# A decoder layer on eight cores: weights cast by their loads, expert casts spaced out, x four tiles ahead in the first norm loop, copies on ScalarE, diagonal masks added on TensorE

## The diff under test

- The ten HBM-to-HBM weight casts and SyncE's ten loads of their results go. GpSimd issues casting loads straight into SBUF: `w_pu`, `w_au` and the first two gate blocks when the projections end, the other two, `w_o` and `w_pg` when attention ends, `pT` and `w_pp` in gate iteration 17. The tiles `gw`, `etmp` are moved so that the first four fit beside attention; the gain and bias of the first norm, which would lie under one of them, are loaded after gate iteration 15 and no longer at the start.
- Expert casts: 43 in attention, each held until its unit's last exp (`s_a`); 13 in the gates, every second iteration from the seventh; one after each of the first ten tiles of the norm loop. The loads of the experts 0 and 1 move from tile 0 to the tiles 10 and 13.
- GpSimd's masks go. TensorE adds `bigm` (30000 where the mask is 0) to the diagonal square of the scores and of the sums by one more matmul each with the identity, so that exp gives 0 there.
- Norm loop: x in four buffers, four tiles ahead, the sum with x written in place; both pairs of copies on ScalarE, float32 first, the one into `X1B` last; router bias ahead of the reciprocal root on VectorE; one sigmoid ahead of the normalisation; the last tile's product (`embed(NT - 1)`) after the routing.

```diff
-    gin16_d = nc.dram_tensor("gin16", [4, 128, 4096], BF16).ap()
...
+        bigm = R(13.375, 0.25, BF16)
-        gw = [k3(R(110 + 8 * j, 8, BF16), 8) for j in range(4)]
+        gw = [k3(R(kb, 8, BF16), 8) for kb in (176, 3, 126, 134)]
...
-        xr = [R(46, 4), R(50, 4)]
-        rbufs = [R(54, 4), R(58, 4)]
+        xr = [R(46 + 4 * j, 4) for j in range(4)]
@@ SyncE
-            sp.wait_ge(d_cgin, 64)
-            sp.wait_ge(s_o, NU)
-            for slot, j in ((0, 0), (1, 2), (2, 1), (3, 3)):
-                sp.dma_start(out=flat(gw[slot]), in_=gin16_d[j]).then_inc(d_gw[slot // 2], 16)
...
+            sp.wait_ge(s_gp, len(GATES) // 2)
+            sp.dma_start(out=g_bc, in_=ln1g_d.partition_broadcast(128)).then_inc(d_ln1, 16)
+            sp.dma_start(out=b_bc, in_=ln1b_d.partition_broadcast(128)).then_inc(d_ln1, 16)
...
-            for i in range(NT + 2):
-                if i < NT:
-                    if i >= 2:
-                        sp.wait_ge(s_r, i - 1)
-                    sp.dma_start(out=xr[i % 2], in_=x_d[i * 128:(i + 1) * 128, :]).then_inc(d_xr[i % 2], 16)
-                if i >= 2:
-                    t = i - 2
-                    sp.wait_ge(s_acc, 2 * t + 2)
-                    sp.dma_start(out=acc_dram[t * 128:(t + 1) * 128, :], in_=x1bs[t % 3]).then_inc(d_acc[t % 3], 16)
+            for i in range(4):
+                load_x(i)
+            for t in range(NT):
+                if t + 4 < NT:
+                    sp.wait_ge(s_nrm, t + 1)
+                    load_x(t + 4)
+                sp.wait_ge(s_acc, 2 * t + 2)
+                sp.dma_start(out=acc_dram[t * 128:(t + 1) * 128, :], in_=x1bs[t % 3]).then_inc(d_acc[t % 3], 16)
@@ TensorE, scores (the same in sums)
-                    ins = pe.matmul(Zb[u % 2][:, a:b], lhsT=NKTp[:, h, kb * 128:(kb + 1) * 128], rhs=QT[:, h // 2, hf * 1024 + a: hf * 1024 + b], start=True, stop=True)
+                    diag = DIAG[u] and a == C0[u]
+                    ins = pe.matmul(Zb[u % 2][:, a:b], lhsT=NKTp[:, h, kb * 128:(kb + 1) * 128], rhs=QT[:, h // 2, hf * 1024 + a: hf * 1024 + b], start=True, stop=not diag)
+                    if diag:
+                        ins = pe.matmul(Zb[u % 2][:, a:a + 128], lhsT=idbf, rhs=bigm, start=False, stop=True)
...
-                if DIAG[u]:
-                    pe.wait_ge(s_spm, nDIAG[u + 1])
-                else:
-                    pe.wait_ge(s_sp, u + 1)
+                pe.wait_ge(s_sp, u + 1)
@@ ScalarE, norm loop
-                    act.activation(out=x1bs[i % 3], in_=rbufs[i % 2], func=AF.Identity, scale=st[:, 2:3], bias=st[:, 3:4]).then_inc(s_nrm, 1)
+                    act.activation(out=x1bs[i % 3], in_=xr[i % 4], func=AF.Identity, scale=st[:, 2:3], bias=st[:, 3:4]).then_inc(s_nrm, 1)
...
+                        act.wait_ge(s_lg, i - 1)
+                    act.copy(out=x1Tfs[i % 2][:, 0:4, :], in_=k3(bank(2), 4)).then_inc(s_td, 1)
+                    act.copy(out=x1Tfs[i % 2][:, 4:8, :], in_=k3(bank(3), 4)).then_inc(s_td, 1)
...
+                    act.copy(out=X1B[:, i, :], in_=x1bs[i % 3]).then_inc(s_xb, 1)
@@ VectorE, norm loop
-                    dve.scalar_tensor_tensor(out=rbufs[i % 2], in0=xr[i % 2], scalar=ALPHA, in1=ps[:, 0:1024], op0=ALU.mult, op1=ALU.add).then_inc(s_r, 1)
+                    dve.scalar_tensor_tensor(out=xr[i % 4], in0=xr[i % 4], scalar=ALPHA, in1=ps[:, 0:1024], op0=ALU.mult, op1=ALU.add).then_inc(s_r, 1)
...
-                    dve.tensor_copy(out=x1Tfs[i % 2][:, 4:8, :], in_=k3(bank(3), 4)).then_inc(s_td, 1)
-                    dve.wait_ge(s_ta, 2 * i + 1)
-                    dve.tensor_copy(out=x1Tfs[i % 2][:, 0:4, :], in_=k3(bank(2), 4)).then_inc(s_td, 1)
@@ GpSimd
+            pool.tensor_scalar(out=bigm, in0=cstf[:, 256:384], scalar1=-30000.0, scalar2=30000.0, op0=ALU.mult, op1=ALU.add).then_inc(s_cbf, 1)
...
+            pool.dma_start(out=flat(wpu_bf), in_=wpu_d).then_inc(d_pu, 16)
+            pool.dma_start(out=flat(wau_bf), in_=wau_d).then_inc(d_pu, 16)
+            pool.dma_start(out=flat(gw[0]), in_=win_d[4]).then_inc(d_gw[0], 16)
+            pool.dma_start(out=flat(gw[1]), in_=win_d[6]).then_inc(d_gw[0], 16)
+            for u in range(NU):
+                fill(u)
+                if u % 4 == 3 and u < 4 * 43:
+                    pool.wait_ge(s_a, u + 1)
+                    cast_next()
+            pool.wait_ge(s_o, NU)
+            pool.dma_start(out=flat(gw[2]), in_=win_d[5]).then_inc(d_gw[1], 16)
+            pool.dma_start(out=flat(gw[3]), in_=win_d[7]).then_inc(d_gw[1], 16)
+            pool.dma_start(out=flat(wo_bf), in_=wo_d).then_inc(d_wo, 16)
+            pool.dma_start(out=flat(wpg_bf), in_=wpg_d).then_inc(d_wpg, 16)
...
-                if it >= 3:
+                if it == 17:
+                    pool.dma_start(out=flat(pT), in_=pT_d).then_inc(d_wpp, 16)
+                    pool.dma_start(out=flat(wpp_bf), in_=wpp_d).then_inc(d_wpp, 16)
+                if it >= 6 and it % 2 == 0:
                     cast_next()
```

More of the change, by code:

```diff
@@ L140, in build @@
         idbf = R(13, 0.25, BF16)
+        bigm = R(13.375, 0.25, BF16)
         MG = k3(R(78, 32, BF16), 8)
-        gw = [k3(R(110 + 8 * j, 8, BF16), 8) for j in range(4)]
+        gw = [k3(R(kb, 8, BF16), 8) for kb in (176, 3, 126, 134)]
         wpu_bf = k3(R(190, 8, BF16), 4)
         wau_bf = k3(R(198, 8, BF16), 4)
-        etmp = [[R(174 + 8 * j + 2 * q, 2) for q in range(4)] for j in range(2)]
+        etmp = [[R(110 + 8 * j + 2 * q, 2) for q in range(4)] for j in range(2)]
         wo_bf = k3(R(142, 16, BF16), 8)
@@ L241, in build @@
         d_tab = sem("d_tab")
-        d_xr = [sem("d_xr0"), sem("d_xr1")]
+        d_xr = [sem("d_xr%d" % j) for j in range(4)]
         d_acc = [sem("d_acc0"), sem("d_acc1"), sem("d_acc2")]
@@ L535, in sums @@
                         pe.matmul(PBp[:, a:b], lhsT=ones_bf, rhs=Sb[:, a:b], start=False, stop=False)
-                    ins = pe.matmul(PBp[:, a:b], lhsT=NKTp[:, h, kb * 128:(kb + 1) * 128], rhs=QT[:, h // 2, hf * 1024 + a: hf * 1024 + b], start=False, stop=True)
+                    diag = DIAG[u] and a == C0[u]
+                    ins = pe.matmul(PBp[:, a:b], lhsT=NKTp[:, h, kb * 128:(kb + 1) * 128], rhs=QT[:, h // 2, hf * 1024 + a: hf * 1024 + b], start=False, stop=not diag)
+                    if diag:
+                        ins = pe.matmul(PBp[:, a:a + 128], lhsT=idbf, rhs=bigm, start=False, stop=True)
                 ins.then_inc(s_pb, 1)
@@ L786, in _, with gate_e @@
                 act.activation(out=etmp[it % 2][1], in_=bank(pb + 1), func=AF.Sigmoid).then_inc(s_sig, 1)
+            def gate_e(i, hh):
+                act.wait_ge(s_pg, 2 * i + 2 - hh)
+                if i >= 1:
+                    act.wait_ge(s_tb, 2 * i - hh)
+                act.activation(out=sgb[hh], in_=bank(4 + hh), func=AF.Sigmoid).then_inc(s_sgb, 1)
             for it in range(NT + 2):
-                if 1 <= it <= NT:
-                    i = it - 1
-                    act.wait_ge(s_x1, i + 1)
-                    act.copy(out=X1B[:, i, :], in_=x1bs[i % 3]).then_inc(s_xb, 1)
+                if it >= 2:
+                    gate_e(it - 2, 1)
                 if it < NT:
@@ L967, in scale_and_bias, with embed @@
                 dve.tensor_scalar(out=st[:, 2:3], in0=y, scalar1=-2.0 ** -13, scalar2=None, op0=ALU.mult).then_inc(nb, 1)
-            dve.wait_ge(d_misc, 64)
+            def embed(i):
+                for hh in (1, 0):
+                    n = 2 * i + 1 - hh
+                    dve.wait_ge(s_pp, n + 1)
+                    dve.wait_ge(s_sgb, n + 1)
+                    if n >= 2:
+                        dve.wait_ge(s_acc, n - 1)
+                    dve.tensor_tensor(out=tb2[hh], in0=bank(6 + hh), in1=sgb[hh], op=ALU.mult).then_inc(s_tb, 1)
+                    dve.wait_ge(s_tb, n + 1)
+                    if hh == 1:
+                        dve.wait_ge(s_xb, i + 1)
+                        dve.wait_ge(s_t1, i + 1)
+                    half = x1bs[i % 3][:, hh * 512:(hh + 1) * 512]
+                    dve.scalar_tensor_tensor(out=half, in0=half, scalar=ALPHA, in1=tb2[hh], op0=ALU.mult, op1=ALU.add).then_inc(s_acc, 1)
+            dve.wait_ge(d_misc, 32)
             for it in range(NT + 2):
@@ L1014, in _ @@
+                    dve.tensor_tensor(out=LOG[:, it - 2, :], in0=ps[:, 2048:2084], in1=br_bc, op=ALU.add).then_inc(s_log, 1)
+                if it < NT:
+                    dve.wait_ge(s_mv, it + 1)
+                    scale_and_bias(STT[:, it, :], it, s_rstd, s_nb)
+                if 2 <= it <= NT:
+                    embed(it - 2)
             T = NT
@@ L1312, in _ @@
                     load_down(0)
+                if i == 13:
                     load_gate(1)
```

122 lines of the change are left out of this document (23 added, 99 removed).

## What the kernel has to compute

```python
proj = x @ w_in                                  # pool | q | k | v | two gates
merged = sigmoid(gate_pool) * (pool_mixer(u) @ w_pu) + sigmoid(gate_attn) * (attn @ w_au)
x = layer_norm(ALPHA * x + merged @ w_o)
y = hierarchical_moe(x)                          # top-1 of 4 groups, top-2 of 8 experts in it, SwiGLU
x = layer_norm(ALPHA * x + y + sigmoid(x @ w_pg) * (p @ w_pp))

# stick-breaking attention, 8 heads of 64, strictly causal (key s < query t):
log_beta, log_rem = log_sigmoid(z), where(causal, log_sigmoid(-z), 0)
later = reverse_cumsum(log_rem) - log_rem
a = where(causal, exp(log_beta + later), 0)
```

## Baseline

| | us |
|---|---|
| three runs | 2040.19, 2083.2, 2098.31 (median 2083.2) |
| profiled execution | 2043.17 |
| its span, slowest core (core 2) | 2041.6 |
| spans of the eight cores | 1976.2 to 2041.6 |

### Its profile

How to read it: one execution, slowest core, us unless ns; L and a number is a source line. 1 busy time by engine, 2 the same in 40 slices (tenths; PEclk the granted TensorE clock), 3 DMA queues, 4 the chain that set the end, 5 groups by cost and what they waited for, 6 DMA issues and landing times.

```text
span 2041.6 us, 30011 instructions; the slowest of 8 cores (1976.2 to 2041.6 us)
## 1 busy us (share of the span) xinstructions
PE 1413.7 (69%) x9482; PEld 791.5 (39%) x9587; DVE 605.4 (30%) x1130; ACT 739.4 (36%) x1131; POOL 612.4 (30%) x821
## 2 busy tenths in 40 slices
PE   4994677676777399920677774069888988792497
PEld 2431222222222144400333342057666766671343
DVE  0721222222222022200555555213222322230157
ACT  0325888888888122200222221022222322230122
POOL 4224322433223033300322221583223332230040
PEclk9997999989999699965788877589889988895798
DMA  9999999999999979999511115568899989899994
GB/s 153 293 348 150 130 111 109 107 111 111 107 112 108 198 99 114 104 123 136 114 63 62 62 61 109 196 187 195 233 258 233 227 246 263 233 232 195 277 300 189
DMA packets 72774, 339.82 MB, mean 166 GB/s; under 512 B 26048, under 2 KB 30656, under 8 KB 48768
## 3 DMA queue, kind: packets, MB, share of 16 engines
q0 software_dynamic: 40400, 158.30, 55.6%
q1 hardware_dynamic: 32224, 179.60, 26.2%
HBM read 572.54 MB, written 175.37 MB: 366 GB/s over the span
## 4 chain that ended last, share of the span: by engine, by line
PE 43%; DMA 15%; ACT 14%; DVE 8%; another core or an unknown queue 8%; issue 8%; POOL 4%; DVEq 0%; ACTq 0%; SPq 0%; POOLq 0%
DMA arena<-w_eu,arena 8%; PE ps L696 6%; PE ps L575 6%; ACT arena L758 5%; PE ps L680 5%; ACT arena L771 5%; PE ps L672 4%; ACT arena L763 4%; PE ps L505 3%; DMA arena<-x 3%; PE ps L619 3%; PE ps L578 3%; POOL xsorted L1328 2%; DMA arena<-gin 1%
## 5 line engine op out<-in xcount | busy, mean ns | idle before, releaser
L672 PE MATMUL ps<-arena 128*128 128x144 bf16 (+1 forms) x2016 | 153.9, 234 | 83.2 <-DMA arena<-w_eg,arena 80.1
L533 PE MATMUL ps<-arena 128*128 128x512 bf16 (+3 forms) x312 | 110.8, 357 | 140.3 <-ACT arena L771 81.4
L931 DVE TENSOR_TENSOR arena<-arena 128x1024 bf16<-128x1024 bf16 (+7 forms) x176 | 95.2, 541 | 317.1 <-PE ps L536 297.3
L696 PE MATMUL ps<-arena 128*72 128x512 bf16 (+1 forms) x729 | 176.5, 381 | 1.9 <-issue 0.2
L680 PE MATMUL ps<-arena 128*128 128x144 bf16 (+1 forms) x2016 | 154.2, 232 | 21.9 <-DMA arena<-w_eu,arena 20.1
L672 PEld LDWEIGHTS ps<-arena 128*128 128x128 bf16 x2016 | 135.4, 104 | 85.2 <-issue 84.9
L763 ACT ACTIVATE arena<-arena 128x128 bf16<-128x128 f32 (+2 forms) x192 | 155.0, 808 | 35.1 <-DVE arena L931 18.7
L771 ACT ACTIVATE arena<-ps 128x128 bf16<-128x128 f32 (+2 forms) x192 | 146.3, 762 | 30.4 <-PE ps L536 26.8
L758 ACT ACTIVATE arena<-ps 128x128 f32<-128x128 f32 (+2 forms) x192 | 147.7, 769 | 18.0 <-PE ps L518 17.6
L1136 DVE TENSOR_TENSOR arena<-ps,arena 128x288 bf16<-128x288 f32 (+1 forms) x126 | 55.5, 441 | 323.0 <-PE ps L680 286.5
L835 ACT ACTIVATE arena<-ps 128x288 f32<-128x288 f32 (+1 forms) x126 | 50.0, 397 | 264.9 <-PE ps L672 236.3
(11 more groups left out here) (185 smaller groups left out, 2198.8 us busy)
## 6 DMA issues: line engine op xcount, KB each, us to landing
weg<-w_eg POOLq DMA_DIRECT2D x22, 1024.0 KB, 99.2
weu<-w_eu POOLq DMA_DIRECT2D x22, 1024.0 KB, 104.1
wed<-w_ed POOLq DMA_DIRECT2D x22, 1024.0 KB, 99.7
arena<-weg SPq DMA_DIRECT2D x22, 1024.0 KB
arena<-weu SPq DMA_DIRECT2D x22, 1024.0 KB
arena<-wed SPq DMA_DIRECT2D x22, 1024.0 KB
ysorted<-arena SPq DMA_DIRECT2D x32, 576.0 KB
xsorted<-arena SPq DMA_DIRECT2D x4, 4096.0 KB, 32.6
```

What stands on the lines that cost most here:

```text
L533: pe.matmul(PBp[:, a:b], lhsT=triU, rhs=sp_u[:, a:b], start=True, stop=False)
L672: ins = pe.matmul(bank(2 + d2)[:, c * rows:(c + 1) * rows], lhsT=wg[:, k, (2 * d2 + c) * 128:(2 * d2 + c + 1) * 128], rhs=XTs[s % 2][:, k, ...
L696: ins = pe.matmul(bank(6 + hh)[0:b - a, :], lhsT=hT[s % 2][:, dc, a:b], rhs=wd[:, dc, hh * 512:(hh + 1) * 512], start=(dc == 0), stop=(dc ...
```

## Timing with the edit

The edit saved 9.8% of the run time.

The changed kernel took 1853.9 us in the median (1835.8 to 1871.4) against 2064.4 us (2040.2 to 2098.3) for the kernel before on the same chip: a ratio of 0.902, with a 95% interval of 0.887 to 0.917. Two of the four executions of each kernel fell into a slower state of the chip, and the ratio is that of the other two, 1842.5 to 2042.9 us in the mean. The profiled execution took 1835.8 us with a span of 1834.3, 207.3 less than the span of before. I had predicted 1822 with a range of 1768 to 1885.

What follows compares the result with a forecast made beforehand. A different limit per stage (ScalarE in attention, TensorE in gates, no full engine in the norm loop, DMA at 0.89 in experts), plus pure waits between; terms summed to -230, 1813 us, forecast 1822, range 1768 to 1885.

Steps and rivals of the forecast that it cites:

- Start: Before attention: moving the gain and bias broadcasts out of the first 20 us saves 5 us.
- Attention: Attention stage: TensorE's waits for GpSimd's masks go, half of the wait counted, added matmuls mostly hidden: 15 us saved.
- Gate weights: Between attention and gates: early loads remove the 29.9 us wait except about 1 us: 29 us saved.
- x at the loop's start: Between gates and norm loop: x waits about 8 to 10 us in place of 92.7: 82 us saved.
- rival 2: At the gates' end: q0 backlog keeps part of the x wait, 55 us in place of 9: +45, 1858 us; chance 0.07.
- Norm loop: From x to routing: periods of 12 us with casts and 11.3 without, 196 us against 295.5: 99 us saved.
- Rival 1: Norm loop, tiles 2 to 9: stores and x loads bound it beside casts, period 17.5: +44, 1857 us; chance 0.07.
- Rest: Routing, scatter, experts and combine: untouched, 0 us.
- Rival 3: Norm loop: VectorE becomes the bound, its additions waiting out GpSimd operations: +48, 1861 us; chance 0.07.
- Rival 4: More goes: no mask wait returns and TensorE alone sets 10.7 us per norm tile: 1770 us; chance 0.05.
- Rival 5: Weight loads: casting into SBUF is no faster than casts between HBM tensors, 9.8 us per MB: 1833 us; chance 0.02.
- Rival 6: Norm loop: store and x load share q1 at 37 us per MB, period 41 in all tiles: 2190 us; chance 0.02.

Runs made afterwards that it cites:

- masks_back: Changed kernel with only the diagonal masks back on GpSimd and the identity matmuls gone: 1870.1 us, attention 514.0 us.
- masks_nowait: Changed kernel with the masks back on GpSimd and without GpSimd's wait for the unit's last exp before a cast: 1853.7 us, attention 506.4 us.
- spread: Changed kernel plus a fourth stored-tile buffer, casts spaced evenly (46 attention, 11 gates, 9 norm loop), expert 0's loads at tiles 10, 11, 12: 1806.6 us, ratio 0.887.
- casts_exp: Changed kernel with the norm loop's ten expert casts issued in the expert stage instead: 1899.8 us, ratio 0.925; norm loop 187.4 us.

## Looking back

### Why the prediction was right, and where its steps missed

The time fell inside the range and 1.7% above the forecast. The profiled execution, which the terms are about, took 1835.8 us, 23 above the sum's 1813. Two terms were too large by 37 us together, and the start, the attention, the gates and the experts gave back some 14, of which 6 are the scatter of the experts' stage; that the miss is so small is partly luck. Most mechanisms were those that I had named. In both terms that were mis-sized I had counted too little of what the DMA engines are asked to do. (The bounds of the terms add up to 1753 and 1930, where the text says about 1751 and 1936.)

- **Start, -5, measured -7.4.** The first xT lands after 17.0 us instead of 23.5, the last w_in after 51.7 instead of 57.4. Right within its bounds.
- **Attention, -15, measured -18.** Right in sign and near in size. The waits of TensorE for GpSimd are gone, and the added matmuls (251 more records of TensorE in the window of the stage) are hidden. I had costed GpSimd's wait before a cast at nothing; masks_back and masks_nowait show 7.6 us for it, but with masks behind it, which the change removes. The waits also were worth more than the half that I took: with the masks back and no such wait the stage is 19.7 us longer.
- **Gate weights, -29, measured -28.8.** Right: 2.4 us remain, and no wait for a gate's weights stands in the chain.
- **x at the loop's start, -82, measured -71.4.** Mis-sized by 11. I had let the casts queue end 4 us after the gates; the last one landed 19.4 us after them (835.6 against 816.2). The sum had supposed that the queue is never idle. The first five gate casts landed 8.9 to 9.7 us after their issue, with 10.4 between two issues, so it was idle for about a microsecond at a time. From the loads of `pT` and `w_pp` on (747 us) the casts took 21 to 26 us to land, and what had been lost early was there at the end. The two broadcasts that were moved to mid-gates landed at 744.4 and 748.3, and the cast issued at 741.9 took 15.5 us, so they took time as well. In spread, where the last cast landed before the gates' end, x waited 12.6 us, near the 8 to 10 that I had taken for an empty queue. This is rival 2 in a small part, 11 us of its 45.
- **Norm loop, -99, measured -72.5.** This is the step that failed: "the store meets it part of the time: I take 12, between 11.3 and 12.9". I asked for the time to landing of one store and never added up the DMA engines' own time. The cast fills 9.8 us and the store and the x load 3.1: 12.9 us per tile, ten times, where TensorE needs 10.4. That is 25 of the 30 us above the quiet loop of casts_exp (18 with the 9.1 us that a cast filled in this loop); the rest is bunching, perhaps the clock. Between two normalisations of the ten tiles with casts 13.5 us passed in the mean of the cores, not 12. On core 4 they took 139 us, where I had 8 x 12 + 2 x 11.3 = 119, and that is 21 of the 27 us missed. Over the whole loop the engines were busy 125 us in q0 and 45 in q1, 170 in all. The loop without casts takes 187, so any bunching had to show. Rival 1 named the right resource and place, with 17.5 us for eight tiles; on core 4 three tiles beside casts were that slow. The burst at tile 10 was sized right: +8, and 18.5 against 10.4 us in casts_exp. My quiet tile, 11.3 by VectorE (whose own sum is 11.0), was too slow: a quiet tile is TensorE's 10.2 to 10.6. The 5.9 us in VectorE's sum are from one start to another and hold its waits; in the quiet part it was busy 28.0 of 45.8 us, not over 85%.
- **Rest, 0.** Right: routing and combine moved by 0.1 and 0.5 us, the experts' mean by 4.6, with some 50 us between cores.

Rival 3 fell. VectorE's addition took this long in the changed kernel (min/median/max ns), after a median of 1455:

```profile
L965 DVE SCALAR_TENSOR_TENSOR arena<-arena x32: 692/693/1955, 866.0 to 1093.4; 128x512 f32<-128x512 f32 x32
```

The median hides that the two engines still meet. 18 of the 32 additions take 0.69 us. The 14 others, the second addition of nearly every tile, begin while a GpSimd operation is under way and take 1.28 to 1.96 us; each ends 0.55 us after that operation. Nine of the quick ones have a GpSimd operation begin beside them and are not drawn out. This agrees with the Trainium skill's rule on the shared ports (SBUF — State Buffer, Who interferes with whom), by which whichever of the two starts first holds them for the whole instruction. Rival 3 fell because VectorE had the time to spare: beside the casts it was busy 99.3 of 175.1 us. Rival 4 (1770) is what casts_exp shows of the loop alone, 187 us. Rival 5 fell: the four direct loads into SBUF at the attention's start landed 8.3, 14.5, 20.4 and 26.9 us after their issue, 6.2 us apart, so they are faster than casts between HBM tensors. Rival 6 did not come about: 41 us per tile appeared only with two casts per tile, and there in every second tile.

### What to carry to other kernels

Beside each stage's busiest compute engine, add up what the DMA engines are asked to do in it, in their own time and not in time to landing, and compare the two per round of the loop. Work that can be moved in time, like these weight casts, cost nothing here while the sum stayed well under the compute engine's, as in attention. It cost 3 us a piece where the sum just passed it, and its whole price, 9 us, beyond that. A wait that is named after a small transfer can be the price of a large one in another queue, as it was here; take the large one away before you give the small one another buffer.

### What the hardware showed that I had not expected

**Two queues share the DMA engines by packets.** In the kernel before, between 190 and 265 us, with casts in q0 and two loads of SyncE in q1 (packets, MB, share of 16 engines):

```profile
q0 software_dynamic: 304, 7.34, 85.9%
q1 hardware_dynamic: 288, 2.10, 13.2%
```

The two got nearly the same number of packets, 304 and 288, and 3.5 times differing bytes. 80 and 32 of these packets are of 4 bytes; the 224 and 256 others carry 32 KB in q0 and 8 KB in q1. The Trainium skill states just this, that each DMA engine takes turns between queue rows at packet granularity (DMA: Bandwidth & Descriptors, Queues, rings and completion order), and the trace agrees. One packet for one packet makes 1 MB in q1 take about four times as long as 1 MB in q0. That fits the 37.0 us of the earlier trace rows for 1 MB beside casts, 3.8 times a cast's 9.8. An x load of half the size took 14.6 us in the median and at most 23.0 in the changed kernel. I had read the rate off without its reason, and gave it to rival 6 instead of to the forecast.

**The clock in attention rose with the masks on TensorE.** Between 170 and 640 us it was granted 0.97 in the changed kernel and 0.97 in spread, against 0.94 before (0.94 over its whole attention too) and 0.90 and 0.93 with the masks back on GpSimd, all on the slowest cores. TensorE was busy 344 of the 470 us, against 330 before and 339 and 337 with the masks back. How much of the 19 us is the clock and how much the waits no run told apart.
